# A decoder block on eight cores: weight conversions begun one by one, mask and second norm vector loaded later

**Profiler page.** The page is one execution under the profiler, slowest core; times in us unless marked ns, Lnnn a source line. Parts: engine busy times, 40 slices in busy tenths (PEclk is TensorE's granted clock), DMA queues, the critical chain, the costliest instruction groups (busy, mean ns, idle before and its releaser), DMA issues.

```text
span 1421.8 us, 33770 instructions; the slowest of 8 cores (1416.3 to 1421.8 us)
## 1 busy us (share of the span) xinstructions
PE 1288.5 (91%) x9216; PEld 738.1 (52%) x9216; DVE 961.5 (68%) x2092; ACT 1022.4 (72%) x2212; POOL 447.6 (31%) x608
## 2 busy tenths in 40 slices
PE   0277479899999999999999999999999999999897
PEld 0034244544765465645764465645664475545544
DVE  1026675488767877688778786788678776787723
ACT  2138687668878788867877787877887797867711
POOL 5002232143323342243313442343223442233322
PEclk9988699999999999999999999999999999999998
DMA  9999999645445555544545454444554455544544
GB/s 150 159 172 164 163 159 161 165 156 158 142 149 192 166 181 175 162 171 157 173 157 176 153 192 166 161 170 144 179 190 153 149 164 179 178 132 144 202 148 163
DMA packets 64036, 233.71 MB, mean 164 GB/s; under 512 B 7152, under 2 KB 7152, under 8 KB 63856
## 3 DMA queue, kind: packets, MB, share of 16 engines
q1 hardware_dynamic: 58176, 211.11, 47.1%
q0 software_dynamic: 5680, 20.45, 11.4%
HBM read 235.20 MB, written 36.70 MB: 191 GB/s over the span
## 4 chain that ended last, share of the span: by engine, by line
PE 74%; DMA 10%; DVE 6%; issue 5%; ACT 4%; another core or an unknown queue 1%; POOL 0%; DVEq 0%; SPq 0%; ACTq 0%; POOLq 0%
PE bk L323 48%; PE bk L448 8%; DMA wring<-scr 6%; PE bk L332 5%; DMA xt<-x 4%; PE bk L396 3%; PE sbk L384 2%; PE bk L357 2%; PE bk L412 2%; DVE cacc L663 1%; ACT probs L594 1%; PE bk L368 1%; PE bk L370 1%; DVE SC L721 1%; PE bk L422 1%
## 5 line engine op out<-in xcount | busy, mean ns | idle before, releaser
L323 PE MATMUL bk<-hT,wring 128*128 128x512 bf16 x2688 | 623.9, 385 | 34.8 <-DMA wring<-scr 26.9
L323 PEld LDWEIGHTS bk<-hT,wring 128*128 128x128 bf16 x2688 | 258.2, 99 | 339.7 <-issue 65.3
L594 ACT ACTIVATE probs<-SC,nm 128x257 bf16<-128x257 f32 x512 | 254.6, 508 | 0.2
L721 DVE CUSTOM_DVE_ANT_0 SC<-sbk,dmask_sb,dc 128x256 f32<-128x256 f32 x512 | 216.7, 479 | 35.3 <-PE sbk L384 25.0
L663 DVE SCALAR_TENSOR_TENSOR cacc<-xr,pv,cacc 128x512 f32<-128x512 f32 x192 | 178.3, 929 | 64.3 <-POOL xr L808 33.5
L825 POOL TENSOR_TENSOR e<-At 128x512 f32<-128x512 f32 x64 | 69.4, 1085 | 276.4 <-ACT At L545 276.2
L601 ACT ACTIVATE PT<-bk 128x1024 bf16<-128x1024 bf16 x128 | 130.6, 1021 | 14.6 <-PE bk L396 14.6
L845 POOL TENSOR_TENSOR mrg<-Mt 128x512 bf16<-128x512 f32 x64 | 93.5, 1460 | 138.2 <-DVE Mt L748 138.2
L618 ACT ACTIVATE Mt<-bk,dc 128x512 f32<-128x512 f32 x128 | 82.9, 685 | 73.7 <-PE bk L323 73.7
L332 PE MATMUL bk<-wring,hT 128*128 128x256 bf16 x1024 | 123.7, 278 | 11.6 <-DMA wring<-scr 11.6
L448 PE MATMUL bk<-wring,mrg 128*128 128x256 bf16 x1024 | 120.5, 275 | 2.7 <-POOL mrg L845 2.6
(11 more groups left out here) (81 smaller groups left out, 1772.8 us busy)
## 6 DMA issues: line engine op xcount, KB each, us to landing
wring<-scr SPq DMA_DIRECT2D x304, 512.0 KB, 4.5
xt<-x SPq DMA_DIRECT2D x32, 512.0 KB, 5.8
xres<-x SPq DMA_DIRECT2D x32, 512.0 KB, 6.7
out<-xres SPq DMA_DIRECT2D x32, 512.0 KB, 7.2
scr<-wP POOLq DMA_DIRECT2D x28, 512.0 KB, 113.2
scr<-wP POOLq DMA_DIRECT2D x5, 1024.0 KB, 134.7
gpre<-gbc SPq DMA_DIRECT2D x1, 512.0 KB, 7.1
gpost<-gbc SPq DMA_DIRECT2D x1, 512.0 KB, 24.1
```

Of the source, the lines that this page charges most:

```text
L323: ins = e.matmul(bank(key)[:], lhsT=ws[:, d, j * 128:(j + 1) * 128], rhs=rhs[:, d, :], start=(d == 0), stop=(d == 7))
L594: e.activation(out=P(H)[:, k, 0:257], in_=SC[s][:, k, :], func=AF.Exp, scale=-1.0, bias=nm[s][:, k:k + 1], accum_out=den[U % 2][:, c:c + 1 ...
L721: e.tensor_tensor_reduce(out=SC[s][:, k, 0:256], in0=SB[k // 2][:, k % 2 * 256:(k % 2 + 1) * 256], in1=msk, scale=-SLOPES[head(p, h, k)], ...
```

**Starting point.**

| | before |
|---|---|
| median of 3 runs | 1422.92 us (lowest 1422.6) |
| profiled execution | 1423.82 us, span of its slowest core 1421.8 us |
| spans of the 8 cores | 1416.3 to 1421.8 us, mean granted clock 0.973 to 0.977 |
| TensorE busy | 1288.5 us (91%) |
| ScalarE, VectorE, GpSimd busy | 1022.4, 961.5, 447.6 us |
| SyncE's DMA queue (q1) | 211.11 MB, 47.1% of the 16 engines' span |
| GpSimd's DMA queue (q0) | 20.45 MB, 11.4% |
| chain that ended last | TensorE 74%, DMA 10%, VectorE 6%, issue 5%, ScalarE 4% |

**Task.**

```python
h = rms_norm(x, pre_norm_g)
rnn_x, rnn_gate, q, k, v, attn_gate, merge_logits = split(h @ w_in)      # 6656 columns
c = causal_depthwise_conv(rnn_x, conv_w, conv_b)                         # 4 taps
y_rnn = rg_lru(c, w_rg_a, b_rg_a, w_rg_x, b_rg_x, lru_lambda)            # block-diagonal gates, linear recurrence
br_rnn = (y_rnn * silu(rnn_gate)) @ w_rnn_out
y_attn = sliding_window_sink_attention(q, k, v, attn_sinks)              # 16 heads, 4 kv heads, window 128, ALiBi
br_attn = (y_attn * silu(attn_gate)) @ w_attn_out
g_rnn, g_attn = split(sigmoid(merge_logits + b_gate))
out = (g_rnn * br_rnn + g_attn * br_attn) @ w_out
x = x + rms_norm(out, post_norm_g)
```

**Patch.** The mask for the scores is issued by SyncE at the first chunk's phase `Q0`, behind the weight loads due there, instead of behind the fourth load of x; the second norm vector at the first chunk's `LR0`, instead of behind the mask. GpSimd begins two conversions instead of nine at each of the first chunk's four `Fq` phases, and one more in front of each of its phases `RX`, `GA`, `MO`, `O` and `RS` of the first chunk. The order of the conversions, and the four at the start, stay.

```diff
@@ SyncE
                     load_x(ch, i)
                     if ch == 0 and i == 0:
                         e.dma_start(out=gpre[:], in_=gbc[0]).then_inc(S["ld_gpre"], 16)
-                    if ch == 0 and i == 3:
-                        e.dma_start(out=dmask[:], in_=dmask_d).then_inc(S["ld_dmask"], 16)
+                elif ph == "Q" and ch == 0 and i == 0:
+                    e.dma_start(out=dmask[:], in_=dmask_d).then_inc(S["ld_dmask"], 16)
+                elif ph == "LR":
+                    if ch == 0 and i == 0:
                         e.dma_start(out=gpost[:], in_=gbc[1]).then_inc(S["ld_gpost"], 16)
-                elif ph == "LR":
                     load_res(ch, i)
@@ GpSimd
             for ph, ch, i in steps(nch, GPSIMD):
+                if ch == 0 and ph in ("RX", "GA", "MO", "O", "RS"):
+                    convert(begun + 1)
                 if ph == "Fq":
...
                     if ch == 0:
-                        convert(begun + 9)
+                        convert(begun + 2)
                         if i == 0:
                             e.dma_start(out=wga[:], in_=wG[0]).then_inc(S["ld_wga"], 16)
                             e.dma_start(out=wgx[:], in_=wG[1]).then_inc(S["ld_wgx"], 16)
```

**Estimate beforehand.** The prediction took the DMA engines to bound the kernel in the first chunk. Gains of 3, 13 and 10 us, 26 us together, less 5 us for the mask gave 21 us: 1402 us, from 1378 to 1426 us.

**After the run.** Change in run time: -0.31%.

| | before | after |
|---|---|---|
| median, runs of the same session | 1423.69 us | 1419.03 us |
| ratio after / before, 95% interval | | 0.9969, 0.9958 to 0.998 |
| span of the profiled execution's slowest core | 1421.8 us | 1415.7 us |
| spans of the 8 cores | 1416.3 to 1421.8 us | 1407.8 to 1415.7 us |

The gain is told apart from noise, but it is a fifth of the forecast.

The account below looks back on a forecast made before the run.

Parts of the forecast that it names:

- begun over the rest of the chunk and the next, where DMA has room: Behind 124 us: 21 pieces' conversions, 87 us of DMA queued at once before, would spread to where DMA has room.
- The 13 us for the load of x: Behind 124 us on the chain: of a 36.12 us load of x, 13 us counted as idle time won.
- The 10 us for the weight load: Behind 124 us on the chain: of a 21.24 us weight load, 10 us counted as won.
- Up to 124 us little can be won: First 124 us: SyncE's needs take 122 us of DMA; the change removes some 3 us, the wait to 99 us stays.
- The mask, named and priced at 5 us: First scores: the mask, issued only after the eighth weight load, is needed there; 5 us set against the gain.
- The rival, late conversions that hold SyncE up: Mask 15 us or more late, GpSimd begins conversions late, SyncE's queue stands behind them: 1440 us; no separate chance given.

**Why the forecast was wrong in its size.**

**The main cause.** The change gained 4.4 us and not 21 because the conversions' DMA work stayed where it was. From 125 to 245 us it took 78.6 us of the DMA engines before the change and 84.5 us after it, and the engines' share between 140 and 245 us is 0.98 to 1.02 in both. With the 21 pieces whose conversions begin behind 120 us left out altogether, the share fell to 0.20 to 0.33, a weight load took 4.1 instead of 14.6 us (median), and the kernel took 1405.6 us, 16.8 us less than before; with the mask's load put back as well, it took 1393.9 us, 27.6 us less. So gains of the forecast's size lie there, but the change did not free them.

**The step that failed: "begun over the rest of the chunk and the next, where DMA has room".** GpSimd's phases of the first chunk come one after the other as soon as its data is there. In the trace after, 31 of the 33 conversions are begun by 208.5 us and the 32nd at 229.7 us; only the last falls behind 245 us:

```profile
208.47 0.59 POOL L781 DMA_DIRECT2D scr<-wP  x1
...
229.74 0.61 POOL L781 DMA_DIRECT2D scr<-wP  x1
...
277.23 0.62 POOL L781 DMA_DIRECT2D scr<-wP  x1
```

Beginning one in front of each phase changes the depth of the queue (a conversion's landing took a median of some 20 us behind 125 us, 113 us before) and not the work in it. The forecast counted phases by chunk and did not ask at which microsecond they run; GpSimd's own timeline of before shows it: from its first gate product (phase `GA0`) on, all these phases but the last run at 119 to 235 us. Nor was the room behind them free. With the mask put back and the last nine pieces begun only from 260 us on, the kernel was 16.2 us ahead of before at 262 us, but the DMA share from 280 to 320 us rose to 0.99 and the lead was 4.4 us at 340 us.

**The 13 us for the load of x, mis-sized.** The forecast took 13 us of a load of 36.12 us. What ScalarE stood idle for it before was 9.10 us, and that went (first before, then after):

```profile
160.61 1.06 ACT L510 ACTIVATE hb<-xt 128x1024 bf16<-128x1024 f32 x1 [9.10 <-DMA xt<-x]
```

```profile
155.92 1.05 ACT L511 ACTIVATE hb<-xt 128x1024 bf16<-128x1024 f32 x1
```

After the change this load, issued at 122.71 us, landed 14.8 us later. But the work ahead of it had been delayed by the mask: GpSimd's first gate product starts 2.5 us later than before (121.82 for 119.32 us), and ScalarE's square of this x 4.69 us sooner. So the load was worth some 7 us of the 13, and these 4.69 us are about the gain of the whole change.

**The 10 us for the weight load, next to nothing of it won.** The load that TensorE waits for at 250 us took 21.24 us before and 21.30 us after, with the engines as full. The idle time ahead of it was 5.40 us and became 4.72 us:

```profile
254.76 5.06 PE L332 MATMUL bk<-wring,hT 128*128 128x256 bf16 x24 [5.40 <-DMA wring<-scr]
```

```profile
249.42 4.45 PE L333 MATMUL bk<-wring,hT 128*128 128x256 bf16 x24 [4.72 <-DMA wring<-scr]
```

With the late conversions left out this wait is not there.

**"Up to 124 us little can be won", right for the DMA engines and wrong for the others.** The forecast added up 122 us of DMA work ahead of this point and took 3 us out of it. The sum held: before, the two queues took 61.0% and 37.0% of the engines' first 124 us, 121.5 us together, and SyncE had passed the 16th weight load at 124.3 us; after the change it had at 122.7 us, 1.6 us sooner for the forecast's 3. But the order inside the 122 us moved: the first projection started at 46.87 instead of 59.65 us. With the mask's load put back the first gate product started at 110.86 instead of 119.32 us. Here the full DMA queue fixed when its last load landed, not how early the engines could use the first.

**The mask, named and priced at 5 us.** The mechanism was right: the mask, behind eight weight loads, landed 28 us after its issue, and TensorE stood 30.18 us. Its price depends on what follows. At the first gate product it cost 11 us (121.82 for 110.86 us with the mask's load put back), which ate the 8.5 us that the earlier start had won there; the forecast's 3 less 5 us come near that sum by luck. At the end, with the conversions in place, putting it back was worth some 2 us, an estimate across two sessions (1415.3 and 1415.9 us, 6.2 us below the kernel before, for 4.4 us). The load of x behind it, issued at 123 us either way, took 8 of the 11 us back: it landed after 29.7 us with the mask in time and after 14.8 us with the mask late, since GpSimd, held by the mask, had begun no conversion between 63 and 122.8 us. With the late conversions left out it was worth 10.8 us. SyncE's part alone, with the old conversions, made the kernel 0.22% slower (1.0012 to 1.0032). So the two parts pull in opposite directions, and by the difference the conversions' part carries the gain; it was not run by itself.

**The rival, late conversions that hold SyncE up, came only in part.** It had the mask 15 us or more late, GpSimd held, SyncE's queue behind the late conversions, and 1440 us. The mask landed at 93.9 us, 39.7 us before, and GpSimd was held. SyncE stood for conversions for 52.4 us, 26.8 us before, but all of it ahead of 121 us, and the 16th weight load went out sooner all the same. In the first 300 us TensorE stood idle for weight loads for 15.2 us, 38.5 us before. Waits for weight loads did come when the conversions were put off further, the last nine pieces begun only from 260 us on: TensorE lost 7.9 us from 280 to 320 us, and the ratio to the kernel before stayed at 0.9954.

**What to carry to other kernels.**

Where a queue is full, beginning transfers one by one moves no work: before counting a gain, take the times at which the new issue points run from the trace and sum the queue's work again for the stretch that was to be relieved, and for the one that is to take it. A stall that disappears is worth only what the next load, issued by something else, does not take back; so put two early wins together before judging either (some 2 us and 10.8 us for the same edit here). A small transfer moved later is worth asking about by its consumer: 256 KB of mask, landing 54 us later than before, stopped TensorE for 30 us.

**What was not expected of the hardware.**

A little less ahead in SyncE's queue moved the start by far more than its DMA time. Taking 0.75 MB of mask and norm vector, some 3 us of DMA by the traces' rates, from ahead of the first weight loads let the first projection start 12.58 us sooner with the conversions unchanged (47.07 for 59.65 us). While the conversions' queue has work, SyncE's queue gets about a third of the engines' time (34.3% from 125 to 245 us before, the conversions 65.5%), and by that share, as an estimate, these 3 us stand for some 9. A load of 512 KB then takes a median of 20.9 us to land; without conversions it takes about 4 us.

The Trainium skill, "DMA: Bandwidth & Descriptors", section "Queues, rings and completion order", says that each DMA engine goes round the queues that have work, packet by packet. The trace of before agrees: in those 120 us, with loads and conversions always waiting, the two queues moved nearly the same number of packets, 2562 and 2671. The shares of time differ because a packet of the conversions took about 1.8 times as long as one of the loads (78.6 us of the engines for 2671 packets, 41.2 us for 2562).
